# Half chunks of the gate weights between a sample attention's samples, and the order of weight rounding around three convolutions

**Profile.** How to read it: one execution, slowest core, us unless ns; L and a number is a source line. 1 busy time by engine, 2 the same in 40 slices (tenths; PEclk the granted TensorE clock), 3 DMA queues, 4 the chain that set the end, 5 groups by cost and what they waited for, 6 DMA issues and landing times. The chain is left out here.

```text
span 2927.4 us, 50203 instructions
## 1 busy us (share of the span) xinstructions
PE 2771.9 (95%) x21654; PEld 2640.4 (90%) x21654; DVE 1734.6 (59%) x2649; ACT 988.5 (34%) x1330; POOL 177.9 (6%) x204
## 2 busy tenths in 40 slices
PE   8999989989999999999999999899899999999997
PEld 7998979979889898899999988899798998989997
DVE  1464577676765747455434746766767657564555
ACT  1433342223342332334224333322333423323342
POOL 0000000010000003100000110000000000031000
PEclk9999999999999999999999999999999999999998
DMA  6776554466656557666547764444666565576763
GB/s 207 191 210 185 158 136 109 126 169 162 169 148 178 145 152 214 194 177 197 159 138 200 205 191 139 125 117 135 156 175 170 152 178 144 158 221 185 209 168 115
DMA packets 832301, 487.87 MB, mean 167 GB/s; under 512 B 26132, under 2 KB 812820, under 8 KB 831602
## 3 DMA queue, kind: packets, MB, share of 16 engines
q1 hardware_dynamic: 810208, 411.98, 52.1%
q0 software_dynamic: 19840, 66.75, 7.3%
q10 hardware_dynamic: 2032, 5.93, 0.6%
HBM read 468.38 MB, written 16.47 MB: 166 GB/s over the span
## 5 line engine op out<-in xcount | busy, mean ns | idle before, releaser
L711 PE MATMUL mb<-xsplit,wsplit 128*128 128x264 f32 (+1 forms) x5312 | 1566.1, 295 | 27.6 <-DVE wsplit L1614 26.7
L712 PE MATMUL mb<-xsplit,wsplit 128*128 128x264 f32 (+1 forms) x5312 | 1518.2, 286 | 0.0
L713 PE MATMUL mb<-xsplit,wsplit 128*128 128x264 f32 (+1 forms) x5312 | 1517.1, 286 | 0.0
L711 PEld LDWEIGHTS mb<-xsplit,wsplit 128*128 128x128 f32 (+1 forms) x5312 | 1010.1, 190 | 61.2 <-issue 42.1
L712 PEld LDWEIGHTS mb<-xsplit,wsplit 128*128 128x128 f32 (+1 forms) x5312 | 1010.7, 190 | 3.7
L713 PEld LDWEIGHTS mb<-xsplit,wsplit 128*128 128x128 f32 (+1 forms) x5312 | 1004.9, 189 | 1.1
L1614 DVE TENSOR_TENSOR wsplit<-ring,wsplit 128x1024 fp32r<-128x1024 f32 (+2 forms) x664 | 777.1, 1210 | 229.2 <-ACT wsplit L1312 216.7
L1312 ACT ACTIVATE wsplit<-ring 128x1024 fp32r<-128x1024 f32 (+2 forms) x664 | 662.3, 1043 | 114.8 <-PE mb L713 73.1
L1354 ACT ACTIVATE gbuf<-mb 128x264 f32<-128x264 f32 x160 | 62.6, 391 | 809.0 <-PE mb L713 783.6
L1665 DVE TENSOR_TENSOR gbuf<-gbuf,mb 128x264 f32<-128x264 f32 x128 | 54.8, 428 | 360.8 <-PE mb L669 271.0
L669 PE MATMUL mb<-work,bring 128*128 128x264 f32 x1024 | 248.5, 385 | 0.0
(11 more groups left out here) (491 smaller groups left out, 2268.9 us busy)
## 6 DMA issues: line engine op xcount, KB each, us to landing
ring<-in_w_in_dram SPq DMA_DIRECT2D x592, 512.0 KB, 4.7
bring<-in_w_branch_dram SPq DMA_DIRECT2D x160, 256.0 KB, 3.4
ring<-in_w_out_dram SPq DMA_DIRECT2D x64, 512.0 KB, 4.4
ring<-in_w_mem_kv_dram SPq DMA_DIRECT2D x32, 512.0 KB, 3.6
work<-in_cache_mem_k_dram POOLq DMA_DIRECT2D x16, 512.0 KB, 6.2
work<-in_cache_mem_v_dram POOLq DMA_DIRECT2D x16, 512.0 KB, 5.5
work<-in_state_gdn_dram POOLq DMA_DIRECT2D x8, 512.0 KB, 5.1
out_s_gdn_dram<-work POOLq DMA_DIRECT2D x8, 512.0 KB, 4.4
```

The lines of the kernel that those rows point to most:

```text
L711: pe.matmul(bank[0:n, 0:T], wh, ah, start=first, stop=False)
L712: pe.matmul(bank[0:n, 0:T], wh, al, start=False, stop=False)
L713: mm = pe.matmul(bank[0:n, 0:T], wl, ah, start=False, stop=last)
```

**Starting point.**

| what | value |
|---|---|
| profiled execution | 2929.16 us, span 2927.4 us |
| median of three runs | 2928.69 us |
| TensorE matmul busy | 2771.9 us (95%) |
| VectorE busy | 1734.6 us (59%) |
| ScalarE busy | 988.5 us (34%) |
| TensorE waiting for VectorE's half chunks (L711 <- L1614) | 26.7 us in 27 waits |
| TensorE waiting for the square behind the convolutions and later ones (L1017 <- L1465) | 13.9 us in 4 waits |
| TensorE waiting for a sample's product (L867 <- L1843) | 7.4 us in 4 waits |
| mean granted TensorE clock | 0.979 |

**Reference program.**

```python
h = x @ w_in                         # one projection; 2048 -> all branches and 5 x 2048 gates
y, buf = causal_conv(conv_in, ...)   # width 4; q, k, v parts go through silu
q_a, k_a = l2norm(q), l2norm(k)      # branch A, gated DeltaNet
# branch B, sparse attention: each sample picks 256 of its 2048 past keys, which are gathered
logits = einsum('bqhd,bqkhd->bqhk', q_blk, k_g) * scale
out = einsum('bqhk,bqkhd->bqhd', softmax(logits), v_g)
# branch E, attention over 256 memory tokens, has the same form for the samples
merged = sum_b sigmoid(gate_b(x)) * (y_b @ w_branch[b])
x = layer_norm(alpha * x + merged @ w_out)
```

**Modification.** TensorE: in the last sample attention (n = 1, the gathered keys) the four gate chunks that were run whole, one ahead of the broadcasts and one behind samples 3, 5 and 7, are dealt as 10 steps ahead and 0, 8, 8, 8, 8, 9, 8, 9 steps behind the samples; `stream(4)` then only books them. The first sample attention (n = 0) keeps its steps. VectorE: in the same place it splits the next weights instead of taking a whole chunk ahead of the samples, takes its chunks behind samples 2, 4, 6 and 7, and splits the chunk beyond behind 2, 4 and 6. In the three convolutions of q, k and v it takes the second chunk between the last two taps instead of behind the convolution, and splits the one beyond. ScalarE takes both chunks ahead of each convolution's silu instead of one ahead and one behind.

```diff
@@ TensorE, sample_attend
-                        deal(n, 10, 1)
+                        fill(10)
...
-                            deal(n, (0, 8, 8, 8, 8, 8, 8, 12)[b], int(b in (3, 5, 7)))
+                            fill(((0, 8, 8, 8, 8, 8, 8, 12), (0, 8, 8, 8, 8, 9, 8, 9))[n][b])
+                        if n:
+                            stream(4)
                         pe.wait_ge(sem.lx_ok, base.lx_ok + n + 1)
@@ ScalarE, convolutions
                     for i, s in enumerate((GQ, GK, GV)):
-                        stream(1)
+                        stream(2)
                         ahead()
                         conv_out(i, s)
-                        stream(1)
@@ VectorE, sample_attend
                         dve.tensor_copy(hi(qrow), bb[0:2 * NB, 0, :]).then_inc(sem.qr_ok, 1)
-                        stream(1)
+                        if n:
+                            ahead()
+                        else:
+                            stream(1)
...
-                            if b in ((1, 3, 5), (3, 5, 7))[n]:
+                            if b in ((1, 3, 5), (2, 4, 6, 7))[n]:
                                 stream(1)
+                            if n and b < 7 and b % 2 == 0 and b:
+                                ahead()
@@ VectorE, conv
                         for k in range(4):
-                            if k == 2:
+                            if k == 2 or (k == 3 and i < 3):
                                 stream(1)
                                 ahead()
...
                     for i, s in enumerate((GQ, GK, GV)):
                         conv(i, s)
-                        stream(1)
```

**Effect.** The kernel now needs 0.53% less time.

The kernel after took 2913.92 us (median of four runs, 2911.84 to 2915.71), the kernel before 2929.15 us beside it (median of four): a ratio of 0.9947 with a 95% interval of 0.9930 to 0.9964, or 15.2 us faster. The profiled execution's span fell from 2927.4 to 2912.3 us.

A forecast was written before the change was run, and what follows sets the result against it. TensorE, busy 95% of the span, was taken as the bound, so only its waits and slow matmuls behind them could be won. 5.0 plus 3.2 us, 8.2 per layer, twice is 16.4 us, less a little: 2914 us, range 2906 to 2923.

The forecast's parts named there:

- The first term: Last sample attention: 5.6 us per layer to be had, less 0.6 us of wait behind the last sample, 5.0 us gain.
- the second: Convolutions of q, k and v: gain of 3.2 us per layer from VectorE's idle time, its splits and ScalarE's copies.
- two waits (3.7 us): Last sample attention: TensorE's waits of 1.60 and 2.08 us for VectorE's product of two samples, to be won.
- 1.9 us of half clock: Last sample attention: loss put at 1.9 us over the four microseconds that the granted clock stands at 0.50.
- 0.6 us for a new wait behind the last sample: Last sample attention: no TensorE wait expected between samples, but 0.6 us behind the last one, taken off the gain.
- The balance of about 33 us of work on both engines: Last sample attention: eight samples with four pairs of splits and merges cost VectorE about 33 us, TensorE's work about as much.
- 68 steps and four branch products: Last sample attention: TensorE's work which, with eight broadcasts, was counted as about as much as VectorE's 33 us.
- 3.6 us of VectorE's idle time back: Convolutions: of VectorE's 6.0 us idle for ScalarE's rounding, the 3.6 us before the last convolution ends are given back.
- 2.4 us of splits in: Convolutions: one more pair of VectorE's splits is put inside, costing 2.4 us per layer.
- 2.0 us of ScalarE's copies out: Convolutions: a pair of ScalarE's copies is taken out from before the square, gaining 2.0 us per layer.
- The waits for the reciprocals: Behind the square that follows the convolutions: these waits were forecast to stay; no size given.
- The way to a slower kernel: Sample attention: VectorE reaches each product 2 us later than counted, six broadcasts and logits wait at half clock; about 2940 us, slower 0.04.

**Why the prediction was right.**

The main cause, shown by undoing each half: TensorE, which is busy for 95% of the span, reaches two points of each layer sooner. In the last sample attention it no longer waits for VectorE's products of query and keys: with the sample attention's edits alone the kernel took 2922.85 us, 7.0 us less than the kernel before, and the two layers' stretches were 4.5 and 4.9 us shorter. In the convolutions ScalarE rounds a second chunk of weights ahead of each silu instead of behind it, so the square that TensorE waits for comes 3.7 us earlier: with the convolutions' edits alone the kernel took 2924.05 us, 5.8 us less, and the stretches were 3.8 and 4.0 us shorter. The forecast of 2914 us, with 5.0 and 3.2 us per layer for the two, met 2913.92 us, with 4.4 and 4.8 us and 3.4 and 3.7 us in the two layers. The first term was about 0.4 us too large and the second about 0.4 us too small; that their sum came so close, 16.4 us forecast and 16.3 in the stretches, is in part luck.

1. *The gap in the sample attention is filled and VectorE keeps pace.* The forecast counted two waits (3.7 us) and 1.9 us of half clock behind them, less 0.6 us for a new wait behind the last sample. The mechanism held: the waits of 1.60 and 2.08 us are gone, the clock in their place is 1.00, and what came in behind the last sample is 0.4 us in the first layer and 0.6 in the second. The waits make 3.3 us in the first layer, which leaves 1.1 of its 4.4. The half clock was still sized well. In the kernel before, 17 weight matmuls in a row start 0.22 us apart, from 1146.66 to 1150.40 us, instead of 0.12 us, which is 1.7 us, and the broadcast ahead of them took 0.3 us longer than others. What the sum left out is that six broadcasts now stand singly among the weight matmuls. A pair in the kernel before took 0.88 us from its start to the second weight matmul behind it (the last two rows), and a single one in the kernel after takes 0.64 us (1144.09 to 1144.73). Two pairs taken apart cost about 0.6 us by that, an estimate, and are most of what is missing.

```profile
1146.66 0.42 PE L712 MATMUL mb<-xsplit,wsplit 128*128 128x264 f32 x1
...
1150.40 0.33 PE L711 MATMUL mb<-xsplit,wsplit 128*128 128x264 f32 x1
...
1155.96 0.72 PE L867 MATMUL bb<-rounded 16*128 16x512 f32 x2
...
1156.84 0.28 PE L712 MATMUL mb<-xsplit,wsplit 128*128 128x264 f32 x1
```

2. *The balance of about 33 us of work on both engines is what makes it work, and it needs VectorE's new order.* With TensorE's steps dealt anew and VectorE left as it was, the kernel took 2926.70 us, only 3.2 us less than before: VectorE reached the first product after a whole chunk's branch product and merge, TensorE waited 1.90 us for it, and 1.39 us for weights that were split too late. The gap had been filled, and more than half of the gain was still lost. The forecast's count for TensorE, 68 steps and four branch products, has the branch products twice, since a gate chunk's 17 steps hold one; no term of the sum was taken from it.

3. *In the convolutions, 3.6 us of VectorE's idle time back, 2.4 us of splits in, 2.0 us of ScalarE's copies out: 3.2 us.* All three were right in sign and nearly in size. With only ScalarE's order changed, the last silu, which starts when VectorE's last convolution ends, came 3.8 us earlier; with VectorE's move as well, 2.3 us of that were taken again by the pair of splits inside the convolution; and ScalarE went from the start of the silu to that of the square in 1.3 us instead of 3.4, with one eviction between them instead of two and a pair of roundings. That gives 3.8 - 2.3 + 2.2 = 3.7 us at the square, and the trace has 3.7. On TensorE's side, on which the forecast said nothing, the same 3.7 us are 2.2 us less waiting for weights and a stretch at a mean clock of 0.68 that is gone.

4. *The waits for the reciprocals stay.* They did: the wait for the second square of a layer, which stands behind a reciprocal, was 2.9 us before and after in the first layer. The wait for the first square kept its length too, 4.0 and 4.1 us, though it had moved by 3.7 us; only the distance from a fixed point ahead of it shows that.

5. *The way to a slower kernel, VectorE 2 us late at each product,* did not come about: none of the six broadcasts that depend on a product waited for it.

What the forecast left unsaid is that one of its own terms is a cost that the change need not have paid. With only ScalarE's order changed, the kernel took 2916.98 us, 12.9 us less than before, against 5.8 us for both engines' edits of the convolutions together. The gain there comes from ScalarE, which no longer holds back the rounding of the next weights until the silu; VectorE's move of a chunk into the last convolution delays the silu, and with it the square that TensorE is about to wait for, by 2.3 us. No run has ScalarE's order together with the sample attention's edits and without VectorE's move; if the two gains add, 12.9 and 7.0 us, it would take about 2910 us, an estimate.

What stays open is a microsecond or two. The stretches sum to 16.3 us and the medians differ by 15.2, and the two halves alone sum to 12.8. Single executions differ by that much: 24 runs of the kernel before lie between 2925.56 and 2935.43 us, and the stretch around a convolution that no edit touches took 105.4 us in one trace and 103.8 in another.

**What to carry to other kernels.**

When the pacing engine stalls, look first at which engine holds back work that is ready, because a wait stands in front of it in that engine's program; here moving a pair of roundings ahead of each silu gave 12.9 us by itself, and moving VectorE's splits between the taps as well left 5.8 us of it. Filling a gap on the pacing engine needs the feeding engine's order to be changed with it, or more than half of the gain, as here, turns into the next wait. And measure a chain between fixed points, since a wait of unchanged length (4.0 and 4.1 us here) can hide that both its ends moved.

**What the runs showed of the hardware.**

The granted clock does not answer alike to like waits. Ahead of the fourth convolution of the first layer, which no edit touches, TensorE waited 2.2 us for a product of VectorE, in the kernel before and in the run that changed only ScalarE's order. The wait and the window of 20 us around it, first before and then in that run:

```profile
PE bb L1010 <- DVE work L2188: 2.2, 1, 2.2
802.00:822.00 20.00, 17.50 (x118) 16.13 (x117) 14.90 (x23) 4.57 (x6) 1.07 (x2) 0.91 0.57 148
```

```profile
PE bb L1010 <- DVE work L2187: 2.2, 1, 2.2
797.00:817.00 20.00, 17.49 (x129) 16.19 (x128) 15.25 (x26) 4.79 (x7) 1.07 (x2) 1.00 0.61 158
```

The clock fell in one and not in the other: in the 2 us right behind the wait it was 0.50 (816 to 818 us) and 1.00 (811 to 813 us). The stretch around it (from line 1178 to line 1202) took 105.4 against 103.8 us. The Trainium skill, page "TensorE: Matmul & The Clock Gate", section "What's actually happening", knows two levels, 1.2 and 2.4 GHz, and says that the point of transition at a kernel's start varies from run to run. These traces agree on the levels, with 0.50 and 1.00 of full speed, and show such a difference between two executions in the middle of the kernel.

A longer wait and a lower clock stood together in the convolutions. Behind the wait of 1.81 us for the square, with only ScalarE's order changed, its eight matmuls took 2.02 us at a clock of 1.00; behind 4.09 us, in the kernel after, they took 3.57 us, and the next window's clock was 0.62:

```profile
395.09 2.02 PE L1017 MATMUL bb<-work,tab 128*128 128x264 f32 x8 [1.81 <-ACT work L1465]
```

```profile
398.39 3.57 PE L1019 MATMUL bb<-work,tab 128*128 128x264 f32 x8 [4.09 <-ACT work L1467]
...
400.00:402.00 2.00, 2.00 (x8) 1.58 (x7) 0.00 (x0) 1.42 (x3) 0.00 (x0) 0.62 0.00 0
```

Little of these 1.5 us was kept. The root that follows on ScalarE waited 0.56 us for the matmuls in the kernel after, and not at all with only ScalarE's order changed, where its table load ended later than the matmuls:

```profile
402.00 1.15 ACT L1473 ACTIVATE work<-bb,tab 128x1056 f32<-128x1056 f32 x1 [0.56 <-PE bb L1019]
```

From the square's matmul to the end of the norms the first layer took 48.4 us in the kernel after and 47.8 us in that run. So the clock that the shorter wait left standing is worth at most about 0.6 us there.
